# Turning the later x tiles by transposing transfers, and loading the attention tables later

**Profiler page.** How to read it: one execution, slowest core, us unless ns; L and a number is a source line. 1 busy time by engine, 2 the same in 40 slices (tenths; PEclk the granted TensorE clock), 3 DMA queues, 4 the chain that set the end, 5 groups by cost and what they waited for, 6 DMA issues and landing times.

```text
span 973.3 us, 16466 instructions; the slowest of 8 cores (962.8 to 973.3 us)
## 1 busy us (share of the span) xinstructions
PE 936.5 (96%) x5686; PEld 447.9 (46%) x5686; DVE 392.6 (40%) x601; ACT 332.3 (34%) x540; POOL 254.6 (26%) x310
## 2 busy tenths in 40 slices
PE   3799999999999999999899999999999999999998
PEld 1356554444554545444344444444444444444443
DVE  2366548656555555786653221111111111111111
ACT  1466546367777787022232210011100111011100
POOL 3277658834222232654431500000000000000000
PEclk9799999999999999999999999999999999999999
DMA  8678556478745953687779891200022000310012
GB/s 179 193 167 166 94 108 105 78 147 182 155 92 113 216 129 109 149 203 199 222 211 212 178 164 45 110 20 1 1 87 87 1 1 1 115 59 0 1 44 86
DMA packets 62978, 107.78 MB, mean 111 GB/s; under 512 B 21937, under 2 KB 37809, under 8 KB 62514
## 3 DMA queue, kind: packets, MB, share of 16 engines
q1 hardware_dynamic: 50658, 70.41, 24.0%
q0 software_dynamic: 12240, 36.31, 23.2%
HBM read 107.84 MB, written 27.83 MB: 139 GB/s over the span
## 4 chain that ended last, share of the span: by engine, by line
PE 84%; DMA 10%; DVE 2%; POOL 2%; issue 1%; ACT 1%; SPq 1%; DVEq 0%; POOLq 0%; ACTq 0%
PE ps L572 31%; PE ps L661 16%; PE ps L339 13%; PE ps L462 11%; DMA out<-xt 4%; DMA xt<-xe 3%; PE ps L542 3%; PE ps L414 2%; PE ps L479 2%; PE ps L438 1%; DMA gl<-gts 1%; POOL rstd L1088 1%; PE ps L495 1%; PE ps L526 1%; PE ps L518 1%
## 5 line engine op out<-in xcount | busy, mean ns | idle before, releaser
L572 PE MATMUL ps<-hT,WGU 128*128 128x512 bf16 x1408 | 306.0, 379 | 0.0
L572 PEld LDWEIGHTS ps<-hT,WGU 128*128 128x128 bf16 x1408 | 137.5, 98 | 165.2
L995 ACT ACTIVATE sgb<-ps 128x512 f32<-128x512 f32 x88 | 52.5, 597 | 359.6 <-PE ps L572 359.6
L799 DVE TENSOR_TENSOR uT<-ps,sgb 128x512 bf16<-128x512 f32 x88 | 60.9, 692 | 248.4 <-ACT sgb L995 248.4
L661 PE MATMUL ps<-WD,uT 128*128 128x512 bf16 x704 | 152.6, 379 | 0.0
L462 PE MATMUL ps<-hT,wgr 128*128 128x512 bf16 x512 | 133.0, 382 | 0.4 <-DVE qq L698 0.4
L661 PEld LDWEIGHTS ps<-WD,uT 128*128 128x128 bf16 x704 | 69.0, 98 | 83.0
L1088 POOL TENSOR_TENSOR rstd<-ssq,mhalf 128x10 f32<-128x10 f32 (+2 forms) x36 | 96.1, 2670 | 38.8 <-DVE ssq L685 38.8
L1103 POOL TENSOR_SCALAR sg<-th 128x512 bf16<-128x512 f32 x64 | 41.4, 650 | 134.4 <-ACT th L944 89.6
L871 DVE TENSOR_TENSOR x2t<-ps,x2t 128x1024 f32<-128x1024 f32 x16 | 19.6, 1225 | 131.4 <-PE ps L661 131.4
L462 PEld LDWEIGHTS ps<-hT,wgr 128*128 128x128 bf16 x512 | 39.5, 97 | 51.8 <-issue 19.3
(11 more groups left out here) (104 smaller groups left out, 942.5 us busy)
## 6 DMA issues: line engine op xcount, KB each, us to landing
xt<-xe SPq DMA_DIRECT2D x30, 512.0 KB, 5.8
WGU<-w_gu POOLq DMA_DIRECT2D x22, 512.0 KB, 9.2
gts<-sg SPq DMA_DIRECT2D x64, 128.0 KB, 3.9
gl<-gts SPq DMA_DIRECT2D x32, 256.0 KB, 5.8
out<-xt SPq DMA_DIRECT2D x16, 512.0 KB, 7.0
x2t<-out SPq DMA_DIRECT2D x16, 512.0 KB, 3.2
out<-x2t SPq DMA_DIRECT2D x16, 512.0 KB, 2.7
WD<-w_dn POOLq DMA_DIRECT2D x22, 256.0 KB, 19.6
```

The source lines that it names most:

```text
L572: ins = PE.matmul(bank(2 * s + half), lhsT=WGU[j][:, half, c, :], rhs=hT[:, c, u * 512:(u + 1) * 512], start=(c == 0), stop=(c == 7))
L799: DVE.tensor_tensor(out=uT[j][:], in0=bank(2 * s + 1), in1=sgb[s][:], op=ALU.mult).then_inc(s_u, 1)
L995: ACT.activation(out=sgb[s][:], in_=bank(2 * s), func=AF.Silu).then_inc(s_silu, 1)
```

**Timings so far.**

| | us |
|---|---|
| median of the timed runs | 973.79 |
| the profiled execution's own time | 974.33 |
| its span in the profile (slowest core) | 973.3 |
| spans of the eight cores | 962.8 to 973.3 |
| TensorE busy | 936.5 (96%) |
| VectorE busy | 392.6 (40%) |
| ScalarE busy | 332.3 (34%) |
| GpSimd busy | 254.6 (26%) |

**Reference program.**

```python
h = rms_norm(x, norm_mix[l])
proj = jnp.einsum('btd,de->bte', h, w_in[l])
q_a, k_a, v_a, q_b, k_b, v_b, g_a, g_b = jnp.split(proj, IN_SPLITS, axis=-1)
...
o_a = neighbourhood_attention(q_a, k_a, v_a, rpb_a[l]).reshape(B, T, A_W)
o_b = sliding_window_attention(q_b, k_b, v_b, sink_b[l], t5_table).reshape(B, T, B_QW)
y = (jax.nn.sigmoid(g_a) * jnp.einsum('bte,ed->btd', o_a, w_branch_a[l])
     + jax.nn.sigmoid(g_b) * jnp.einsum('bte,ed->btd', o_b, w_branch_b[l]))
x = x + jnp.einsum('btd,de->bte', y, w_out[l])
h = rms_norm(x, norm_ffn[l])
u = jax.nn.silu(jnp.einsum('btd,df->btf', h, w_gate[l])) * jnp.einsum('btd,df->btf', h, w_up[l])
x = x + jnp.einsum('btf,fd->btd', u, w_down[l])
```

**Modification.** From tile 8 on (`XD = 8`) `x_turn` and `h_copy` are no longer called. A new function of SyncE, `x_transpose`, writes the tile from `hb` into `hT` by one transposing transfer, issued behind the store of the values of the tile two before. `v_group` and ScalarE's next use of the `hb` buffer wait for that transfer, on the semaphores `s_qT` that the query transfers use later; those counts rise by 48. The loads of both tables leave tile 12 of the key loop and are issued by GpSimd ahead of its query stage, after three loads of gate weights; ScalarE's ten table steps move from query tiles 1 to 10 to tiles 6 to 15.

```diff
--- before.py
+++ after.py
@@ -266,6 +266,7 @@
     unitsA = [(hh, cb, kt) for cb in CBS for hh in range(2) for kt in range(10)]
     KAv = KAT[:].rearrange("p a (k b x c) -> p a k b x c", b=8, x=2, c=16)
     NXP = 6
+    XD = 8
     VONES = (0, 1, 5, 6, 18, 19)
 
     def hT_of(e):
@@ -340,7 +341,10 @@
             return ins
 
         def v_group(e):
-            PE.wait_ge(s_hT, e + 1)
+            if e < XD:
+                PE.wait_ge(s_hT, e + 1)
+            else:
+                PE.wait_ge(s_qT[e % 4], 16 * ((e - XD) // 4 + 1))
             if e == 0:
                 PE.wait_ge(s_w["vA"], 16)
             if e >= 2:
@@ -352,7 +356,7 @@
             if e == 0:
                 PE.wait_ge(s_w["kA"], 16)
             if e == 19:
-                PE.wait_ge(s_hT, NE)
+                PE.wait_ge(s_hT, XD)
             elif e >= 2:
                 PE.wait_ge(s_qn, e - 1)
             ins = project(e, "kA", bank(bk))
@@ -405,7 +408,7 @@
                 PE.wait_ge(s_expA, n - 1)
             if n < 8:
                 for t in (2 * n, 2 * n + 1):
-                    PE.wait_ge(s_qT[t % 4], 32 * (t // 4 + 1))
+                    PE.wait_ge(s_qT[t % 4], 48 + 32 * (t // 4 + 1))
             for pl in range(2):
                 p = 2 * hh + pl
                 for par in range(2):
@@ -586,7 +589,7 @@
             v_group(e)
         for e in range(NE):
             if e in FRONT:
-                if FRONT[e] + 1 < NE:
+                if FRONT[e] + 1 < XD:
                     x_turn(FRONT[e] + 1)
                 v_group(FRONT[e])
             if e >= 2:
@@ -694,7 +697,7 @@
             if m == NE:
                 DVE.wait_ge(s_proj, NE)
             if m >= NE + 4:
-                DVE.wait_ge(s_qT[m % 4], 32 * ((m - NE) // 4))
+                DVE.wait_ge(s_qT[m % 4], 48 + 32 * ((m - NE) // 4))
             DVE.tensor_tensor(
                 out=(qq[m % 4] if m >= NE else qn[s])[:, 0:w].rearrange("p (h d) -> p h d", d=64),
                 in0=bank(proj_bank(m), 2)[:, 0:w].rearrange("p (h d) -> p h d", d=64),
@@ -878,7 +881,9 @@
                 ACT.wait_ge(s_xwy[e], 16)
             else:
                 ACT.wait_ge(s_xld[e % 8], 16 * ((e - NXP) // 8 + 1))
-            if e >= 4:
+            if e - 4 >= XD:
+                ACT.wait_ge(s_qT[e % 4], 16 * ((e - 4 - XD) // 4 + 1))
+            elif e >= 4:
                 ACT.wait_ge(s_xtr, e - 3)
             ACT.activation(out=hb[e % 4][:], in_=xt[e % 8][:], func=AF.Square,
                            accum_out=ssqx[:, e:e + 1]).then_inc(s_stat, 1)
@@ -1011,12 +1016,13 @@
             square(NE + tt)
             if tt < 2:
                 turned(NE - 2 + tt)
-            if 1 <= tt <= 10:
-                table_step(tt - 1)
+            if tt >= 6:
+                table_step(tt - 6)
         for g in range(3):
             gate_tanh(g)
 
-        ACT.wait_ge(s_hT, NE)
+        for i in range(4):
+            ACT.wait_ge(s_qT[i], 48)
         for i in range(NV):
             ACT.wait_ge(s_vst[i], 16 * len(range(i, NE, NV)))
         for n in range(NA):
@@ -1166,15 +1172,14 @@
             rsqrt(e)
             if 2 <= e < 10 and e % 2 == 0:
                 load_w("qA" if e < 6 else "qB", (e // 2 - 1) % 2, 2)
-            if e == 12:
-                POOL.dma_start(out=tabAsb[:], in_=tabA).then_inc(s_tabA, 16)
-                POOL.dma_start(out=tabBsb[:].rearrange("p a b -> p (a b)"), in_=tabB).then_inc(s_tabB, 16)
 
         POOL.wait_ge(s_proj, NE)
         for i in range(NV):
             POOL.wait_ge(s_vst[i], 16 * len(range(i, NE, NV)))
         for q in range(3):
             load_wg(q)
+        POOL.dma_start(out=tabAsb[:], in_=tabA).then_inc(s_tabA, 16)
+        POOL.dma_start(out=tabBsb[:].rearrange("p a b -> p (a b)"), in_=tabB).then_inc(s_tabB, 16)
         for tt in range(NT):
             rsqrt(NE + tt)
         for g in range(3):
@@ -1238,6 +1243,11 @@
             SP.wait_ge(s_hs, e - 4)
             SP.dma_start(out=xt[e % 8][:], in_=xe[e * 128:(e + 1) * 128, :]).then_inc(s_xld[e % 8], 16)
 
+        def x_transpose(e):
+            dst, c0 = hT_of(e)
+            SP.wait_ge(s_hs, e + 1)
+            SP.dma_start(out=dst[:, :, c0:c0 + 128], in_=hb[e % 4][:], transpose=True).then_inc(s_qT[e % 4], 16)
+
         def v_store(e):
             SP.wait_ge(s_vev, e + 1)
             if e in VONES:
@@ -1301,6 +1311,8 @@
         for e in range(NE):
             if e in FRONT:
                 v_store(FRONT[e])
+                if XD <= FRONT[e] + 2 < NE:
+                    x_transpose(FRONT[e] + 2)
                 if FRONT[e] + 8 < NE:
                     x_load(FRONT[e] + 8)
 
@@ -1315,7 +1327,7 @@
             gate_store(g)
 
         for i in range(4):
-            SP.wait_ge(s_qT[i], 128)
+            SP.wait_ge(s_qT[i], 176)
         va_load(1)
         for n in range(NA):
             for g in GATE_AT[n]:
```

**Predicted.** Up to about 140 us TensorE was taken to bound the value-and-key stage, with a chain of waits as floor. 973.8 - 3.2 (gain) + 1 (first tiles) + 1 (tables) = 972.6 us, range 967 to 981.

**After the run.** Change in run time: +3.2%.

| | before | after |
|---|---|---|
| median of the timed runs, us | 974.23 | 1002.34 |
| ratio, 95% interval | | 1.0323 [1.0293, 1.0353] |
| the profiled execution's own time, us | 974.33 | 1006.66 |
| spans of the eight cores, us | 962.8 to 973.3 | 981.0 to 1005.6 |

The kernel became about 3% slower: 3.2% by the ratio, 2.9% by the medians. One of the four executions before took 1139.7 us, in a slow state in which one die or both run at a lower clock; without it the median before is 973.8 us, and executions in that state are in no ratio and in no other time given here.

What follows compares the result with a forecast made beforehand.

Steps and rivals of the forecast that it cites:

- The waiting for the first tiles: Value-and-key stage: TensorE waits 1 us in all for first transposed x tiles; transfer estimated 5.0 us, needed after 6.8.
- The strongest way to the other side: x transfers queue behind x loads, landing after 11 us; 25 us for twelve tiles, about 996 us; slower by over 2%: 0.05.
- The tables: Query stage: tables issued about 145 us land after 15.4 us or more, ScalarE wants them near 161; cost 1 us.
- The gain: Value-and-key stage: two tiles fall from 10.10 us to a 9.30 us floor of waits; 0.40 us a tile, about eight tiles, 3.2 us.

**Why the prediction was wrong.**

**The main cause.** The kernel took 1002.3 us instead of 974.2 because its transposing transfers came late beside the loads that GpSimd issues. The x transfers landed in 3.2 to 3.5 us when only stores ran beside them; while the query weights (`WqB`) were loading, the slowest of each core took 8.5 to 19.1 us. TensorE waited 9.6 to 17.4 us for them, 16.2 on the slowest core. Core 2, which did not have the lowered clock of that core, ended 30.9 us later than before: 17.4 are such waits and 7.2 a wait behind query transfers that were late beside the tables. With the transfers alone, and the tables where they had been, the kernel took 999.5 to 1012.7 us against 968.8 to 972.1 before, and the first transposing transfer of the queries started at 163 to 183 us instead of 148. With the query weights loaded ahead of the first x transfer it started at 154 to 157, the rest of the change being kept, and the time fell to 985.6 and 990.0 us.

**The waiting for the first tiles.** The prediction put 1 us to it: a transfer of 5 us in time alone, with 6.8 us to spare and x loads ahead of it. This is the step that failed: the waits were 9.6 to 17.4 us. It measured the transfer where it ran beside little, in the query stage, and asked only what stood ahead of it in SyncE's queue; by its own figures an x load ahead made 11 us, 4.2 too many, and it gave no reason for 1 us in place of that. With x loads alone beside them, once the query weights were out of the way, the transfers landed in 3.8 to 6.4 us, within the 6.8, and TensorE waited at most 1.8 us for them: there the term would have held. The loads of GpSimd's queue, in flight through most of this stage, were left out, though they share the 16 engines, which were busy 84% of 60 to 80 us already. In the Trainium skill, "Advanced Engine Details and Errata", the section on the X-bar transpose says that transposing transfers are as fast as regular ones. Here a transposing transfer of 256 KB landed in 3.4 us beside stores, and with the query weights early x loads of 512 KB landed in 3.2 to 5.5: the times agree, the bytes moved in them do not quite. The 16.1 us beside software loads are far from it.

**The strongest way to the other side.** It was named as transfers queued behind the x loads, landing after 11 us, for 996 us. The size was about right by luck, and the culprit was not: with the query weights loaded early, transfers behind the x loads of the same queue landed in 3.8 to 6.4 us. The 25 us were to come from twelve late tiles; what came were two to five waits a core, and the query stage on top.

**The tables.** 1 us was put to ScalarE's wait for them. With the tables moved alone the kernel took 980.1 and 982.5 us against 968.8 to 972.1. The query stage took 58 to 63 us instead of 51.7, and ScalarE waited 1.19 us for its table on core 3: that part was right. The rest came from the query transfers, of which the first three landed in 21.0 to 23.3 us beside the tables on that core. VectorE waited 11.49 us for its buffer and TensorE 8.54 us for VectorE. The term asked when the tables land, not what they do to the transfers that were there before.

**The gain.** Forecast were 0.40 us a tile, from 5.05 down to the floor of 9.30 us for two. Most of it is there where nothing is late. With the query weights early, TensorE's values of five tiles took 23.72 us on core 0 where they had taken 25.27 before, 0.31 us a tile less. SyncE's timeline of core 5 shows seven x transfers in a row, in 28.05 / 6 = 4.68 us each on average:

```profile
82.88 1.52 SPq L1250 DMA_TRANSPOSE hT<-hb  x1
...
110.93 1.29 SPq L1250 DMA_TRANSPOSE hT<-hb  x1
```

A single wait of 8 us eats more than the 3.2 us of all eight tiles.

**The slowest core.** The prediction summed one core. The waits differ from core to core (first query transfer 156.8 to 175.3 us), and the metric takes the worst of eight: the spread of the spans grew from 10.5 to 24.6 us. A part of that spread is the lower clock of four cores, told at the end.

**The parts do not add.** The transfers alone cost 3.0% in the execution without a lowered clock (999.5 over 970.4 us), the tables alone about 1.1% (981.3 over 970.4), and both together about 3%, not 4.1: moved out of the key loop, the tables no longer hold up the transfers of tiles 18 and 19, which landed in 3.2 to 3.5 us after the change and in 9.8 to 23.5 us with the tables left in place.

Left open is how the software loads hold the transfers up. On core 5 engines that were busy all the time moved only 41 to 97 GB/s where the two met, and plain loads of about the same engine time left 284 to 317 GB/s; but with the tables moved alone the engines of core 3 moved 145 to 193 GB/s from 150 to 170 us, and the query transfers were late all the same. No run tells the descriptors made by software from the conversion from float32 to bf16, which all these loads have in common.

**What to carry to other kernels.**

Before work moves from an engine to a transfer, list every load in flight in that stretch, of all queues, and take the landing time from a stretch that is as full; one taken from an emptier stretch says little. A transposing transfer belongs where no software load runs beside it, and moving the load elsewhere helps only if no other transfer with little slack stands there. A gain of 0.4 us a tile is not worth a chain in which one late landing costs 8 us on the worst of eight cores.

**What the runs showed of the hardware.**

Each long wait cost twice. Around the end of the 8.84 us that TensorE stood still on core 5, its granted clock was 0.54 and 0.50 in two stretches of 4 us, the lower level of 1.2 GHz, and the next value group took 3.57 us; the one before had taken 2.27, at 0.81, and at 1.00 it takes 1.89.

In the profiled execution after, cores 0, 1, 4 and 5 ran at a granted clock of 0.81 from about 120 to 220 us, between the two levels: the 128x512 products of core 5 took 436 ns on average from 120 to 150 us, and 379 on core 2, at 1.00. All four had stood still for some us at a time before; so had cores 2, 3, 6 and 7, which came back to 1.00. Its cost shows in the query stage: on these four cores TensorE waited under 1 us there for VectorE, and the stage still took 62.2 to 63.3 us. By estimate, 51.7 us at 1.00 are 51.7 / 0.81 = 63.8 at 0.81; so on the slowest core the clock, and not the tables, set the length of that stage. It is not the main cause of the slower kernel. At 1.00 for most of that stretch core 2 still ended at 994.1 us, and in the other three executions after, in which no core's mean clock was under 0.978, the time was 1001.9 to 1002.7 us.

In the Trainium skill, "TensorE: Matmul & The Clock Gate", the part on the clock gate speaks of a current limit at 13/16 of the clock for a whole die, once three of its cores run dense products. The 0.81 agrees with 13/16; that in this execution two cores of each die had it and two did not, and that in the profiled execution before all eight cores ran their products at 1.00 from 60 to 300 us, does not.
